# Six of eighteen x units turned by DMA instead of by TensorE

## The diff under test

Units 12 to 17 in order of arrival (SAMPLE, HALO and the prompt's 12 to 15) are turned by two transposing DMAs each, asked for by SyncE after its last loads, straight from `xnb` to `xnT`. Who read them after ScalarE's eviction now waits for the DMAs. HALO's place in `xnT` is aligned, and two of its columns are copied to tile 0's edge by ScalarE. The load of the k and v weights comes after all six have landed, the first q weights after the second Q event.

```diff
-NXB, NXN, NWS = 6, 4, 5
+NXB, NXN, NWS, NXT = 6, 4, 5, 12
@@ make_plan, next_x
-        add("X", i)
+        if i < NXT:
+            add("X", i)
...
-        if i in (9, 13):
-            add("L", "wq%d" % (i // 4 - 2))
+        if i == 17:
+            add("L", "wq0")
@@ make_plan
     k = ITEM[0, 0]
+    plan.append(("E", HALO))
...
-            if t == NX:
+            if t == 1:
+                add("L", "wq1")
+            elif t == NX:
                 add("L", "wq2")
@@ build_program
-    BASE = 16544
-    R1 = 145600
+    BASE = 16768
+    R1 = 145504
-        xnT = sb("xnT", -32, [128, 8, TOK + 2], BF16)
+        xnT = sb("xnT", -256, [128, 8, TOK + 16], BF16)
@@ xcol
-            return slice(EDGE + 2, EDGE + 130) if u == HALO else ucol(u)
+            return slice(EDGE + 16, EDGE + 144) if u == HALO else ucol(u)
+        def wait_unit(e, i):
+            if i < NXT:
+                e.wait_ge(s_xev, i + 1)
+            else:
+                e.wait_ge(d_xt[i % NXN], 32 * ((i - NXT) // NXN + 1))
@@ sync_program
+            def turn_x(i):
+                e.wait_ge(s_xn, i + 1)
+                for h in range(2):
+                    e.dma_start_transpose(out=xnT[:, 4 * h:4 * h + 4, xcol(XU[i])],
+                                          in_=xnb[i % NXN][:, 512 * h:512 * h + 512]).then_inc(d_xt[i % NXN], 16)
+
             for i in range(10, NX):
                 load_x(i)
             e.dma_start(out=rot[:], in_=tab_d).then_inc(d_rot, 16)
...
                 e.dma_start(out=dst, in_=src).then_inc(d_const, 16)
+            for i in range(NXT, NX):
+                turn_x(i)
@@ tensor_program, "U"
-                    e.wait_ge(s_xev, XI[q + n - 1] + 1)
+                    for u in range(q, q + n):
+                        wait_unit(e, XI[u])
@@ tensor_program, "B"
-                        e.wait_ge(s_xev, max(XI[u] for u in (range(4 * t - 4, 4 * t) if t else (SAMPLE, HALO))) + 1)
+                        for u in range(4 * t - 4, 4 * t) if t else (SAMPLE, HALO):
+                            wait_unit(e, XI[u])
                     if k == ITEM[0, 0] and ty == 0:
-                        e.wait_ge(s_edge, 1)
+                        e.wait_ge(s_edge, 2)
@@ tensor_program, "Q"
-                            e.wait_ge(s_xev, NX)
+                            e.wait_ge(s_xev, NXT)
@@ scalar_program
+                elif ev[0] == "E":
+                    wait_unit(e, XI[HALO])
+                    e.copy(out=xnT[:, :, EDGE + 2:EDGE + 4], in_=xnT[:, :, EDGE + 16:EDGE + 18]).then_inc(s_edge, 1)
@@ vector_program, norm_x
-                if i >= NXN:
+                if i >= NXN + NXT:
+                    e.wait_ge(d_xt[i % NXN], 32 * ((i - NXN - NXT) // NXN + 1))
+                elif i >= NXN:
@@ gpsimd, load_wq
-                    e.wait_ge(s_xn, (10, 14)[i])
+                    for n in range(NX - NXN, NX):
+                        wait_unit(e, n)
```

More of the change, by code:

```diff
@@ L409, in build_program @@
         convh = sb("convh", 109920, [128, 8, 3])
-        KT = sb("KT", 110592, [128, NU, 2, 128], BF16)
-        V65 = sb("V65", 119808, [128, NU, 4, 65], BF16)
-        ring = [sb("ring%d" % i, 129216 + 2048 * i, [128, 8, 128], BF16) for i in range(RING)]
+        KT = sb("KT", 110496, [128, NU, 2, 128], BF16)
+        V65 = sb("V65", 119712, [128, NU, 4, 65], BF16)
+        ring = [sb("ring%d" % i, 129120 + 2048 * i, [128, 8, 128], BF16) for i in range(RING)]
         xbuf = [sb("xbuf%d" % i, 36864 + 4096 * i, [128, D]) for i in range(NXB)]
         xnb = [sb("xnb%d" % i, 61440 + 2048 * i, [128, D], BF16) for i in range(NXN)]
-        xsq = [sb("xsq%d" % i, (69632, 112640)[i], [128, D], BF16) for i in range(2)]
+        xsq = [sb("xsq%d" % i, (69632, 112544)[i], [128, D], BF16) for i in range(2)]
         wst = [sb("wst%d" % i, 80384 + 4096 * i, [128, 1024]) for i in range(NWS)]
-        idf = sb("idf", 110592, [128, 128])
+        idf = sb("idf", 110496, [128, 128])
         nwb = sb("nwb", 100864, [128, D])
@@ L442, in build_program @@
         za = [sb("za%d" % i, R2 + (32896, 16384)[i], [128, 8, 256]) for i in range(2)]
-        za_s = sb("za_s", 129216 + 2 * 2048, [128, 8, 128])
+        za_s = sb("za_s", 129120 + 2 * 2048, [128, 8, 128])
         PT = [sb("PT%d" % i, R2 + 41088 + 4096 * i, [128, 2, 2, 512], BF16) for i in range(2)]
         th_a = sb("th", R2 + 49280, [128, 512])
-        th = [th_a[:].rearrange("p (k d) -> p k d", d=64), xnT[:, :, EDGE + 2:EDGE + 130].bitcast(F32)]
+        th = [th_a[:].rearrange("p (k d) -> p k d", d=64), xnT[:, :, EDGE + 16:EDGE + 144].bitcast(F32)]
         oT = [sb("oT%d" % i, R2 + (16384, 24576)[i // 2] + 1024 * (i % 2), [128, 4, 128], BF16) for i in range(4)]
@@ L457, in build_program @@
         wo = sb("wo", R2 + 32896, [128, 8, 1024], BF16)
-        xo = [sb("xo%d" % i, 110592 + 4096 * i, [128, D]) for i in range(4)]
+        xo = [sb("xo%d" % i, 110496 + 4096 * i, [128, D]) for i in range(4)]
         xo += [sb("xo%d" % (i + 4), 4096 * i, [128, D]) for i in range(9)]
@@ L465, in build_program @@
         d_st, s_id = sem("state_full"), sem("id_cast")
+        d_xt = [sem("xn%d_turned" % i) for i in range(NXN)]
         d_ws, s_wc = [sem("wst%d_full" % i) for i in range(NWS)], sem("w_cast")
```

## The computation

```python
xn = _rms_norm(h, norm_w)
p = jnp.einsum('ntd,de->nte', xn, w_in)
q, k, v, z_a, b, c, hc, z_b, g_a, g_b = jnp.split(p, _split_points(), axis=-1)
q = _rope(_rms_norm(q, q_norm_w), pos);  k = _rope(_rms_norm(k, k_norm_w), pos)
o_a = attend(q, k, v, sinks)                     # window of 128, blocks of 128
u = jnp.where(valid[None, :, None], c * hc, 0)
o_b = b * _causal_conv(u_ext, conv_w)            # width 3
br_a = einsum(o_a * silu(z_a), w_proj_a);  br_b = einsum(o_b * silu(z_b), w_proj_b)
mixed = sigmoid(g_a) * br_a + sigmoid(g_b) * br_b
return h + jnp.einsum('ntd,de->nte', mixed, w_out), k, v, u_ext
```

## Where the time went without the edit

| what | before |
|---|---|
| median of the runs | 774.11 us |
| the profiled execution: own time, span of its slowest core (core 2) | 774.57 us, 773.3 us |
| spans of the eight cores | 768.9 to 773.3 us |
| granted TensorE clock | 0.999 to 1.000 |
| busy: TensorE, VectorE, ScalarE, GpSimd | 96%, 63%, 49%, 12% |
| TensorE's idle time from 54 to 96 us, by its waits | 2.6 us: 1.3 and 0.6 on `ybuf`, 0.4 on `ubuf`, 0.3 on `xnb` |
| `ScalarE COPY s_xnT<-p_pair`, the 18 evictions | 1010 ns each |
| `s_wqkv` loads, issue to landing | 9.5 / 12.0 / 15.6 us (least, median, most) |
| GpSimd asks for `wqkv` (k, v), then for `wqkv` (q0) | at 53.80 us, at 65.15 us |

### Profiler output for the unedited kernel

How to read it: one execution, slowest core, us unless ns; L and a number is a source line. 1 busy time by engine, 2 the same in 40 slices (tenths; PEclk the granted TensorE clock), 3 DMA queues, 4 the chain that set the end, 5 groups by cost and what they waited for, 6 DMA issues and landing times.

```text
span 773.3 us, 15919 instructions; the slowest of 8 cores (768.9 to 773.3 us)
## 1 busy us (share of the span) xinstructions
PE 742.6 (96%) x5060; PEld 394.1 (51%) x5060; DVE 485.4 (63%) x821; ACT 376.2 (49%) x911; POOL 94.5 (12%) x184
## 2 busy tenths in 40 slices
PE   2999999999999999899999999999999999999998
PEld 1776644454444444365555666665544444444443
DVE  2777687888888978756888676777523323233333
ACT  3676454568988988855654554454111111111000
POOL 1143252100111000100000111112111111100000
PEclk9999999999999999999999999999999999999999
DMA  8967631384849447990332455557733359401984
GB/s 256 318 211 135 82 62 27 52 138 53 109 62 135 66 61 101 136 91 14 52 56 49 77 82 77 76 84 97 109 56 55 55 90 212 80 1 57 321 289 150
DMA packets 72625, 81.83 MB, mean 106 GB/s; under 512 B 47520, under 2 KB 48288, under 8 KB 71904
## 3 DMA queue, kind: packets, MB, share of 16 engines
q0 software_dynamic: 16672, 33.19, 29.6%
q1 hardware_dynamic: 55872, 47.63, 26.7%
HBM read 93.78 MB, written 13.51 MB: 139 GB/s over the span
## 4 chain that ended last, share of the span: by engine, by line
PE 82%; DMA 6%; DVE 4%; ACT 4%; issue 3%; SPq 0%; DVEq 0%; ACTq 0%; POOL 0%; POOLq 0%
PE p_pair L874 28%; PE p_pair L737 19%; PE p_pair L756 10%; PE p_pair L891 8%; PE p_pair L799 7%; PE p_pair L720 3%; DMA s_qT<-s_qb 3%; PE p_pair L780 2%; PE p_pair L839 2%; PE p_pair L829 2%; ACT s_qb L1017 1%; DMA s_wst<-w_b 1%; DMA s_oT<-s_onb 1%; DMA s_nwb<-norm_w 1%; PE p_pair L711 1%
## 5 line engine op out<-in xcount | busy, mean ns | idle before, releaser
L737 PE MATMUL p_pair<-s_xnT,s_ring 128*128 128x512 bf16 (+2 forms) x1152 | 221.8, 343 | 5.6 <-DVE s_gbuf L1131 3.3
L737 PEld LDWEIGHTS p_pair<-s_xnT,s_ring 128*128 128x128 bf16 x1152 | 101.4, 97 | 110.4 <-issue 8.0
L874 PE MATMUL p_pair<-s_xnT,s_ring 128*128 128x512 bf16 x512 | 121.0, 378 | 0.0
L756 PE MATMUL p_pair<-s_wqkv,s_xnT 128*128 128x512 bf16 x416 | 98.0, 379 | 0.0
L1038 ACT ACTIVATE s_PT<-p_pair 128x1024 bf16<-128x1024 f32 x66 | 67.6, 1024 | 54.3 <-PE p_pair L780 51.8
L874 PEld LDWEIGHTS p_pair<-s_xnT,s_ring 128*128 128x128 bf16 x512 | 49.2, 97 | 57.5 <-issue 0.5
L1426 POOL DMA_DIRECT2D s_ring<-w_g x64 | 33.9, 539 | 315.6 <-PE p_pair L839 118.6
L799 PE MATMUL p_pair<-s_xnT,s_wza 128*128 128x256 bf16 (+1 forms) x576 | 70.9, 267 | 0.9 <-DVE s_za L1212 0.8
L1017 ACT ACTIVATE s_qb<-s_qr,s_rq 128x64 bf16<-128x64 f32 x272 | 68.7, 334 | 0.3 <-ACT s_rq L1009 0.3
L756 PEld LDWEIGHTS p_pair<-s_wqkv,s_xnT 128*128 128x128 bf16 x416 | 40.2, 97 | 47.4
L1227 DVE SCALAR_TENSOR_TENSOR s_sgb<-s_sgb,p_pair 128x512 f32<-128x512 f32 x32 | 21.9, 686 | 62.2 <-PE p_pair L874 62.2
(11 more groups left out here) (126 smaller groups left out, 938.0 us busy)
## 6 DMA issues: line engine op xcount, KB each, us to landing
s_ring<-w_g POOLq DMA_DIRECT2D x64, 256.0 KB, 6.3
s_xbuf<-xin SPq DMA_DIRECT2D x18, 512.0 KB, 7.7
s_xo<-xin SPq DMA_DIRECT2D x17, 512.0 KB, 8.8
y<-s_xo SPq DMA_DIRECT2D x34, 256.0 KB, 5.1
s_ring<-w_b POOLq DMA_DIRECT2D x24, 256.0 KB, 6.0
s_wst<-w_b SPq DMA_DIRECT2D x8, 512.0 KB, 7.7
s_wqkv<-w_qkv POOLq DMA_DIRECT2D x6, 512.0 KB, 12.0
s_wza<-w_za POOLq DMA_DIRECT2D x8, 256.0 KB, 6.9
```

Of the source, the lines that this page charges most:

```text
L737: ins = e.matmul(o, lhsT=ring[ch % RING][:, kk, :], rhs=xnT[:, kk, c0:c0 + width], start=(kk == 0), stop=(kk == 7))
L756: ins = e.matmul(bank(Q_BANK[t % 4]), lhsT=xnT[:, k, xcol(u)], rhs=wqkv[w % 2][:, k, :], start=(k == 0), stop=(k == 7))
L874: ins = e.matmul(merge_bank(*ev), lhsT=ring[ch % RING][:, k, :], rhs=(xnT, qT, xnT, obT)[ty][:, k, c0:c0 + 512], start=(k == 0), stop=(k = ...
```

## Forecast, written ahead of the run

The prediction took TensorE, 96% busy, to bound the kernel: 774.1 - 2.7 (transposes) + 1.0 (net wait at tile 0) + 0.3 (weights) = 772.7 us, with a range of 770.4 to 778.0 us.

## On the chip

Run time stayed within half a per cent, up by 0.48%.

| | before | after |
|---|---|---|
| median | 774.08 us | 777.55 us |
| ratio, 95% interval | | 1.0048 [1.0036, 1.0061] |
| profiled execution: span of the slowest core (core 2) | 773.3 us | 776.4 us |
| granted clock by core | 0.999 to 1.000 | 0.995 to 0.998 |
| TensorE's wait at tile 0, by core | none | 4.0 to 6.0 us |

The kernel is slower by 3.5 us. The last row finds 3.1 us of them in one stretch of 50 us; it is read from TensorE's timelines, from the start of the last transposes that both kernels have to the start of the fourth product with `wqkv`.

What follows compares the result with a forecast made beforehand.

Steps and rivals of the forecast that it cites:

- 1.0 us of net wait at tile 0: At tile 0: a new wait of about 2 us for HALO, about half given back in VectorE's later waits.
- HALO lands near 65 us, so tile 0 waits about 2 us: Tile 0, first reader of SAMPLE and HALO, wanted HALO about 62.7 us; its queued DMA was expected near 65 us.
- The strongest other way: Small constants stay slow, HALO lands near 70 us, TensorE stands 7 us at tile 0; kernel about 777.5 us.
- VectorE gives back half of the wait: While TensorE waits about 2 us at tile 0, VectorE catches up, shortening its later waits by about half of that.
- Six units' transposes are 2.7 us on the path that sets the end: Six sets of eight transposes leave TensorE's queue, each 0.45 us: 2.7 us gained unless a new wait replaces them.
- 2.6 us of waits on VectorE: From 54 to 96 us, taken as TensorE's only idle time, so work leaving its queue would be gained.
- The late k and v weights cost 0.3 us: Asked for near 80 us, landing at 90 to 92 us; first Q event at 91 us: no wait or one microsecond.

## Looking back

### Why the prediction was wrong

The prediction was 772.7 us, faster by 1.4 us. The kernel became slower by 0.48% [0.36, 0.61], 777.55 us.

**The main cause.** The transposing DMA of HALO (the 128 rows ahead of the core's first) stands in SyncE's queue behind the rotary table and four constants, and lands 0.8 to 2.8 us later than ScalarE needs it. ScalarE, which has to copy two of HALO's columns to the edge of tile 0, stands for it that long, and TensorE stands 4.0 to 6.0 us, by core, at tile 0, the first reader; nothing stood there before. The run that shows it has the whole change, with the DMAs of the decoding rows and of HALO asked for ahead of the tables. ScalarE then stood for HALO's DMA on no core, TensorE's wait fell by 0.9 to 2.8 us, and the part of the kernel from the last transposes that both kernels have to the fourth product with the q, k and v weights took 46.9 us in the mean of the cores, where the change has 49.9 us and the kernel before 46.8 us. The kernel took 774.9 us: 1.0021 [1.0007, 1.0035] of before, against 1.0048 [1.0036, 1.0061]. Of the 3.0 us by which that part got shorter, 0.6 were waits for the convolution's weights, which went with the same edit.

The other part of the wait, 3.0 to 3.5 us with the DMA out of the way, is the copy's place: it comes behind the previous tile's work on ScalarE, which hangs on VectorE. It is the larger part of the wait and a small part of the loss, for it mostly replaces waits on VectorE that TensorE would have had anyway. With all units turned by TensorE and only the weights late, it stood 2.8 us on all cores, but the waits on VectorE fell from 2.6 to 0.4 us, and the same part of the kernel took 46.9 to 47.1 us on the five cores whose clock stayed full. Moving the copy to HALO's eviction took the wait away on every core, and that part went from 47.5 to 47.4 us in the mean; the kernel took 773.4 us (1.0000 [0.9990, 1.0010]) against 774.0 us (1.0010 [0.9990, 1.0031]). With four units turned by DMA the same move made it 48.5 us instead of 47.6 us.

Behind the wait TensorE's clock is granted at half, the 1.2 GHz level, on all eight cores. One such fall cost 1.4 us for 40 matmuls (5.08 against 3.71 us, with only the weights late); in the change it cost 1.4 to 2.5 us by core, an estimate from TensorE's busy time and granted clock in slices of half a microsecond.

The prediction's steps, one by one. Its sum was 2.7 us gained, less 1.0 us of net wait at tile 0 and 0.3 us for the late weights. In the mean of the cores the runs have 2.7 us gained, less 3.6 us of net wait (5.2 of wait, 1.6 of VectorE's waits given back), less 0.7 us for the weights, less 1.9 us of clock, a loss of 3.5 us by this count and of 3.1 us as measured.

- *HALO lands near 65 us, so tile 0 waits about 2 us.* This is the term that was most mis-sized. The landing was nearly right: 66.5 us on core 2. The wait was 4.0 to 6.0 us. What failed is that the reader was taken to be released by the landing. It is released by ScalarE's copy. The prediction did not look at the copy's place in ScalarE's order, nor at ScalarE's later work, which stands behind the copy while that waits. The strongest other way, with 7 us and 777.5 us, named the right time by luck: it took the constants to stay slow, and they landed in 7.9 us, not 18.4.
- *VectorE gives back half of the wait.* It gave back 1.6 us, from 2.6 to 1.0 us. That is more than the 1 us assumed, but less than a third of the wait.
- *The clock.* It is in no term, and cost 1.4 to 2.5 us.
- *Six units' transposes are 2.7 us on the path that sets the end.* They left TensorE, but would have been worth little even without a wait at tile 0. With tile 0 put one tile later and the copy two ScalarE operations earlier, TensorE waits for the copy 0.3 us at most, and the part of the kernel named above took 46.3 us (774.0 us for the kernel); the kernel before with the same reordering took 46.3 us too (772.6 us). In the mean of the cores 0.9 us came back as waits on VectorE, 3.3 us against 2.4 us, and an estimated 1.7 us as halved clock behind the longest of them, of 2.3 us. With four units by DMA and no wait at tile 0, 1.4 us of 1.8 us came back as waits on VectorE. The prediction read 2.6 us of waits on VectorE as small change, where they were the sign that much of what leaves TensorE here comes back as waits.
- *The late k and v weights cost 0.3 us.* They landed in time for their own reader: asked for at 81.63 us, both halves there at 93.2 us, first read at 95.4 us. But DMA is idle there only to 84 us: on core 2 of the kernel before its engines are busy for a share of 0.01 at most from 78 to 84 us, and of 0.7 and more from 86 us. These are the loads of the ring, the convolution's weights, and they were delayed: 9.4 to 14.6 us from issue to landing instead of 4.1 to 8.1 us, and TensorE waited 3.3 us on core 2, 0.9, 0.8 and 0.4 us on three others, nothing on four. The step looked at one reader and not at who is next in the queue. With late weights and the copy at HALO's eviction, and all units turned by TensorE, the kernel took 773.4 us (1.0000 [0.9990, 1.0010]), so this alone is no main cause; with four units by DMA and no wait at tile 0 the ring's waits were 0 to 3.3 us by core, and the kernel took 776.3 us. Why it falls on some cores and not on others was not settled.

The Trainium skill, "PSUM — Partial Sum Buffer", section "Engine vs sequencer instructions", says that the queues of ScalarE, VectorE and GpSimd are strict first in, first out. The trace agrees: in the run with tile 0 one tile later the copy, whose data had landed at 68.4 us on core 3, ran at 73.7 us behind an operation that waited for VectorE. Had this been asked of the diff's new ScalarE instruction, a wait of some 2.6 us at tile 0 was there to be read in the kernel before. On core 3 the operation that the copy would stand behind ended at 66.3 us, 2.6 us later than tile 0 began (TensorE, then ScalarE):

```profile
63.70 1.53 PE L737 MATMUL p_pair<-s_xnT,s_ring 128*128 128x132 bf16 x24
65.58 0.72 ACT L961 ACTIVATE s_ybuf<-s_ubuf,s_convw 128x512 f32<-128x512 f32 x1 [1.27 <-DVE s_ubuf L1179]
```

What stays open: with HALO's DMA ahead of the tables the slowest core is still 1.4 us slower than before, though that part of the kernel is as short and the mean span of the cores is 0.2 us longer. And 774.0 us for the reordered change against 772.6 us for the reordered kernel before is more than that part shows, but the two intervals, [0.9987, 1.0029] and [0.9985, 1.0006], overlap. The whole change with both HALO's DMA ahead of the tables and tile 0 later was not run.

### What to carry to other kernels

Ask of every new instruction, however small, behind what it stands on its in-order engine, and what stands behind it: a copy of 0.2 us held TensorE for 2.8 us. Then ask what the wait costs, for a wait is not a loss: these 2.8 us replaced waits on VectorE and cost 0.1 to 0.3 us where the clock stayed full, while 2 us more, for a DMA that its queue held back, cost the kernel its loss. Before counting work taken off a busy engine as gain, read the short waits between its instructions in that very stretch: if a chain through other engines ends them, much of the work comes back as waits. And when a transfer is moved in time, look at what is asked for next on its queue, not only at its own reader.

### What the runs showed of the hardware

- Transposing DMAs (128x512 bf16, SBUF to SBUF) beside casting loads are very slow. Alone they land 2.4 to 2.5 us after issue; behind the table loads 5.2 to 9.3 us (cores 0, 2 and 3 of the change). With the whole change and the q, k and v weights asked for at their old, early places, so that their 512 KB casting loads are in flight, the median of core 3 was 12.2 us and the longest 34.1 us, while the casting loads took 24.4 instead of 12 us. From 60 to 98 us on that core the queue of the transposes kept the DMA engines for 78% of their time, for 1.44 MB.
- The Trainium skill, "Advanced Engine Details and Errata", section "X-Bar Transpose (TRN2)", says that transpose DMAs are as fast as regular ones. These traces speak against it, by the share of the DMA engines' time that the queue took: 83.5% of 30 us for 8.05 MB of plain loads (kernel before, core 2, 20 to 50 us), 50.2% of 16 us for 1.18 MB of transposes with nothing beside them (the change, core 0, 64 to 80 us). That is 3.1 against 6.8 us per MB, and 21 us per MB in the company of the casting loads above.
- An idle time of 2.79 us at the same place was followed by the half clock on three cores of eight and by the full clock on five, in one execution. One such fall cost 1.4 us. With tile 0 later and the copy earlier, idle times of 0.9 to 1.3 us and, 1.1 us of work later, of 2.3 us were followed by the half clock on all eight cores.
